# A norm run as a lagged pipeline over token tiles, and two matmul slots taken side by side at two stage starts

## The chip, the cores and the metric

The program runs on one core of one Trainium2 chip. The metric is device time in microseconds (us) of one execution, the median of several runs. The engines are TensorE (PE; its weight loads are listed as PEld), VectorE (DVE), ScalarE (ACT), GpSimd (POOL) and SyncE (SP), which issues the DMAs here. They run side by side and wait for one another by semaphores.

## The reference

512 tokens of 1024 features pass through two blocks. The first has two layers of feed-forward, a mixer and another feed-forward; it is not touched. The second block, after its input is scaled by a norm `h`, computes

```
z = modulate(rms_norm(x, pre_norm_mix), sh1, sc1) @ w_in          # 19 column tiles of 128
y = concat(rms_norm(rnn), rms_norm(att)) @ w_out                  # second output projection
x = x + (1 + g1) * rms_norm(y, post_norm_mix)
h = modulate(rms_norm(x, pre_norm_mlp), sh2, sc2)
y = square(relu(h @ w_ff1)) @ w_ff2
x = x + (1 + g2) * rms_norm(y, post_norm_mlp)
```

with `rms_norm(x, g) = x * rsqrt(mean(x*x) + 1e-6) * g` over the 1024 features of a token. The change touches the first line's first two column tiles, and the stretch from `y` to the first two column tiles of `w_ff1`.

## The kernel before, in words

All matrix products are made in three parts for precision: each operand is split into a high part (written by ACT, `w_hi`, `u_hi`) and a low part (the rest, written by DVE, `w_lo`, `u_lo`), and PE computes hi*hi, lo*hi and hi*lo (function `three`, L1026 to L1028). Weights come in slots, 128 output columns by up to 8 k tiles of 128; a ring of four slots holds them. SP loads a slot's raw weights once its place is free, ACT splits off the high part (`split_hi`, L610) and DVE the low part (`split_lo`, L1430), two slots ahead of use. `slot_mm` waits for a slot's weights, then runs 8 k tiles of three matmuls over 512 tokens into that slot's PSUM bank, `proj[slot.pos]`. The order of work on every engine is written out by hand; each engine runs its queue in program order, and semaphores with counted values (`row_sq`, `row_rms`, `row_inv` and so on) tie them.

**Input projection of the second block.** DVE and ACT make the modulated input `u` tile by tile (`shifted` at L812 to L815 on ACT, `modulated` at L1769 to L1773 on DVE); each of the 8 tiles raises `u_ready`. PE's slot 0 waits for the tile before each k step, the other slots have all of it. ACT and DVE each do "ahead(s)", the weight split of slot s+2, at the head of slot s; slot 4 needs the place of slot 0, so its split waits until slot 0 is done.

**Second output projection.** Here tokens are on the partitions: four pairs of weight slots (i = 0 to 3), and in each pair four token tiles t of 12 matmuls (`token_pair`, L1345 to L1347). Pairs 0 and 1 hold the first half of the inputs (rnn) for feature halves 0 and 1, pairs 2 and 3 the second half (att). ACT evacuates pairs 0 and 1 with the rnn scale (L945, `yr_ready`), and takes the root for the att scale into `r_att` (L948) between the two; PE waits for that root (`row_rms` 2) before tile 1 of pair 1, since its bank held the sums. ACT then scales the four token tiles of `h` (L950, `h_sized`), splits two slots (`out_ahead(2)`), squares `y` of half 0 with a row sum (L962), and splits the first two up slots (`out_ahead(3)`). DVE evacuates pair 2 with the att scale added (`normed_y`, L2020), applies the gain (`gained_y`, L2028), and makes its part of the splits.

**The norm behind it.** For each token tile t, with half 1 out of pair 3:

- DVE: `normed_y(1, t)` (L2020), `gained_y(1, t)` (L2028); `inverse_h(t-1)`: mean of squares (L2041), reciprocal of the root (L2043), a diagonal matrix with it (L2045, `h2_diag`); then the reciprocal of y's root (L2053) and the residual add in two halves (L2058, `h2_ready`).
- ACT: square of `y` half 1 with its sum (L962), root (L982); then `h_norm(t-1)`: squares of the two halves of the new `h` (L962) and the root (L975), which needs DVE's mean.

So DVE's add for tile t waits for the root of y of the same tile, and DVE's inverse of tile t-1 stands ahead of that add. Once all four diagonals are there, PE turns `h` back to features on partitions, scaled by the diagonal: 8 feature tiles m, four transposing matmuls each (L1389, `ut_done`). ACT and DVE alternate in adding shift and scale (L989, L2064), ACT writes `u_hi` (L994), DVE `u_lo` (L2068, `u_ready`). Then the feed-forward `ff` follows: 8 up slots (`slot_mm`), evacuated by DVE (L2082) and squared by ACT (L1006, L1008), and 8 down slots in token pairs. In `ff` too ACT and DVE first split slot i+2 and then wait for slot i.

```
sq_y  = lambda half, t: (row_sq, 3 * t + 3 if half and t else QT * half + t + 1)
rms_y = lambda t: (row_rms, 2 * t + 2 if t else 3)
inv_y = lambda t: (row_inv, 2 * t + 4)
```

Such lines hold the counts that a wait is for, as they follow from the order of the increments.

## Time and profile before

| what | us |
|---|---|
| median of 3 runs | 3127.89 (3127.45 to 3128.27) |
| profiled execution, its own time | 3130.95 |
| its span, first to last instruction | 3129.1 |
| PE busy in the span | 3052.0 (98%) |
| DVE, ACT, POOL busy | 1723.4, 1060.0, 291.5 |
| mean granted TensorE clock | 0.987 |

The profile is of one execution. Times in its views are us from the span's start. In a timeline a row has start, duration, engine, line, operation, output and inputs, and in brackets the idle time of the engine before it and what ended it. PE's matmuls are pipelined: a row's duration is longer than the distance to the next one's start. The granted clock is 1 at 2.4 GHz and 0.5 at 1.2 GHz.

### The profile page before, as it was taken

What the parts mean: (1) busy time and instruction counts of PE and PEld (TensorE: products, weight loads), DVE (VectorE), ACT (ScalarE), POOL (GpSimd) and SP (SyncE); (2) the same over time, 40 slices, a digit from 0 to 9 for tenths busy, and PEclk for the clock granted to TensorE, in tenths of its full rate; (3) what the DMA queues carried; (4) which work ended last, traced back from release to release, by engine and by line L of the source; (5) the groups of instructions that cost most, each with busy time, mean ns of one, the idle gap of its engine ahead of it and who ended that gap; (6) DMA issues with size and microseconds to landing.
All of it is one profiled execution on the core that took longest, in us unless ns stands there. A gap on an engine that the chain in (4) does not pass through costs nothing. (4 is left out here: it accounts for less than half of the span.)

```text
span 3129.1 us, 39351 instructions
## 1 busy us (share of the span) xinstructions
PE 3052.0 (98%) x13548; PEld 2449.2 (78%) x13548; DVE 1723.4 (55%) x2469; ACT 1060.0 (34%) x1630; POOL 291.5 (9%) x236
## 2 busy tenths in 40 slices
PE   8999999999999999999999999999999799989999
PEld 6888888778888887888878877888888575668887
DVE  6555564565654556555456365555546767453334
ACT  4222323342332235322232333232224545542223
POOL 1000200000200023000020000200003215500000
PEclk9999999999999999999999999999999898999999
DMA  4232222113323222432232212333222320012222
GB/s 185 96 136 98 88 100 90 42 53 111 141 94 141 96 84 86 152 134 101 86 103 94 69 42 74 111 141 138 98 94 81 148 72 21 34 68 95 100 94 80
DMA packets 87961, 303.13 MB, mean 97 GB/s; under 512 B 10400, under 2 KB 20768, under 8 KB 86688
## 3 DMA queue, kind: packets, MB, share of 16 engines
q1 hardware_dynamic: 87840, 301.59, 27.4%
q8 instruction: 67, 1.10, 0.1%
q14 instruction: 54, 0.44, 0.0%
HBM read 299.45 MB, written 2.10 MB: 96 GB/s over the span
## 5 line engine op out<-in xcount | busy, mean ns | idle before, releaser
L1026 PE MATMUL proj<-u_hi,w_hi 128*128 128x512 f32 x2616 | 1029.4, 394 | 27.7 <-DVE u_lo L1435 21.1
L1028 PE MATMUL proj<-u_hi,w_lo 128*128 128x512 f32 x2616 | 1020.7, 390 | 0.0
L1027 PE MATMUL proj<-u_lo,w_hi 128*128 128x512 f32 x2616 | 1020.6, 390 | 0.0
L1430 DVE TENSOR_TENSOR w_lo<-raw,w_hi 128x1024 fp32r<-128x1024 f32 (+4 forms) x575 | 657.8, 1147 | 499.6 <-ACT w_hi L610 492.3
L610 ACT ACTIVATE w_hi<-raw 128x1024 fp32r<-128x1024 f32 (+4 forms) x575 | 538.0, 948 | 356.9 <-PE proj L1028 232.2
L1026 PEld LDWEIGHTS proj<-u_hi,w_hi 128*128 128x128 f32 x2616 | 492.5, 188 | 143.0 <-DVE u_lo L1435 27.3
L1027 PEld LDWEIGHTS proj<-u_lo,w_hi 128*128 128x128 f32 x2616 | 492.9, 188 | 104.1 <-issue 3.4
L1028 PEld LDWEIGHTS proj<-u_hi,w_lo 128*128 128x128 f32 x2616 | 492.6, 188 | 103.4
L1026 PE MATMUL proj<-a_hi,w_hi 128*128 128x512 f32 x960 | 379.9, 396 | 1.6 <-DVE a_lo L1727 0.9
L1028 PE MATMUL proj<-a_hi,w_lo 128*128 128x512 f32 x960 | 374.1, 390 | 0.0
L1027 PE MATMUL proj<-a_lo,w_hi 128*128 128x512 f32 x960 | 373.8, 389 | 0.0
L1446 DVE TENSOR_TENSOR work<-proj,rs 128x512 f32<-128x512 f32 x260 | 179.3, 690 | 293.1 <-PE proj L1028 292.8
L1026 PEld LDWEIGHTS proj<-a_hi,w_hi 128*128 128x128 f32 x960 | 180.4, 188 | 41.2 <-issue 2.6
L1028 PEld LDWEIGHTS proj<-a_hi,w_lo 128*128 128x128 f32 x960 | 180.2, 188 | 38.0
L1027 PEld LDWEIGHTS proj<-a_lo,w_hi 128*128 128x128 f32 x960 | 180.4, 188 | 36.4
L652 ACT ACTIVATE a_hi<-work 128x512 f32 (+1 forms) x88 | 55.6, 632 | 441.4 <-DVE work L1501 441.4
L523 POOL TENSOR_TENSOR acc<-h 128x512 f32<-128x512 f32 x6 | 6.2, 1040 | 2097.5 <-DVE h L1519 1320.4
L1519 DVE SCALAR_TENSOR_TENSOR h<-proj,h 128x512 f32<-128x512 f32 x96 | 66.2, 690 | 165.6 <-PE proj L1028 165.5
L649 ACT ACTIVATE work<-work 128x512 f32<-128x512 f32 x88 | 55.6, 632 | 265.7 <-DVE work L1446 265.7
L1504 DVE TENSOR_TENSOR a_lo<-work,a_hi 128x512 f32 (+1 forms) x88 | 61.0, 693 | 80.9 <-ACT a_hi L652 80.9
L616 ACT ACTIVATE u_hi<-h,vec 128x512 fp32r<-128x512 f32 x48 | 34.8, 724 | 141.3 <-DVE h L1519 82.3
L528 POOL TENSOR_TENSOR acc<-acc,sq 128x512 f32<-128x512 f32 x42 | 67.5, 1608 | 3.3
(399 smaller groups left out, 2835.3 us busy)
## 6 DMA issues: line engine op xcount, KB each, us to landing
raw<-in_ffn_gu SPq DMA_DIRECT2D x174, 512.0 KB, 3.5
raw<-in_in_w SPq DMA_DIRECT2D x68, 512.0 KB, 3.4
raw<-in_ffn_dn SPq DMA_DIRECT2D x64, 512.0 KB, 3.4
raw<-in_ff SPq DMA_DIRECT2D x64, 512.0 KB, 3.5
gate<-in_ada SPq DMA_DIRECT2D x8, 3072.0 KB, 11.5
raw<-in_ffn_dn SPq DMA_DIRECT2D x32, 384.0 KB, 3.0
raw<-in_in SPq DMA_DIRECT2D x18, 512.0 KB, 3.5
raw<-in_mla_out SPq DMA_DIRECT2D x16, 512.0 KB, 3.4
```

What stands on the lines that cost most here:

```text
L528: pool.tensor_tensor(acc, acc, sq, ALU.add).then_inc(sum_ready, 1)
L610: act.activation(wt(w_hi, slot, slot.tiles), wt(raw, slot, slot.tiles), ACT.Copy)\
L616: act.activation(u_hi(m), h(m), ACT.Copy, scale=gain[:, m:m + 1]).then_inc(u_hi_ready, 1)
L649: act.activation(work(2 + q), work(q), ACT.Tanh, scale=0.5).then_inc(tanh_ready, 1)
L652: act.activation(a_hi_t[:, bass.ds((2 * it + q) * S, S)], work(8 + q), ACT.Copy)\
L1026: pe.matmul(out, w_h, x_h, start=first, stop=False)
L1027: pe.matmul(out, w_h, x_l, start=False, stop=False)
L1028: return pe.matmul(out, w_l, x_h, start=False, stop=last)
L1430: dve.tensor_tensor(wt(w_lo, slot, slot.tiles), wt(raw, slot, slot.tiles), wt(w_hi, slot, slot.tiles).bitcast(F32), ALU.subtract).then_inc ...
L1446: return dve.tensor_tensor(dst, proj[:, slot.pos, :], rs, ALU.mult)
L1504: dve.tensor_tensor(a_lo_t[:, at], work(8 + q), a_hi_t[:, at].bitcast(F32), ALU.subtract)\
L1519: dve.scalar_tensor_tensor(at, proj[:, slot.pos, :], 0.25, at, ALU.mult, ALU.add)\
```

## The change

It does four things. On ACT the scaling of `h` (L950) moves ahead of the eight evacuations. In the norm, DVE's loop over token tiles becomes one of six steps: at step t it evacuates tile t, adds tile t-1 (`added_h`) and inverts tile t-2; on ACT `h_norm` lags two tiles instead of one, and the counts are renumbered. At the input projection and at the first up slots, PE takes the first two slots side by side (`two_slots`): per k tile three matmuls of the one and three of the other, after waiting for both slots' weights. At the up slots, PE turns only four feature tiles first and the other four between the k steps.

```diff
--- before.py
+++ after.py
@@ -364,16 +364,16 @@
 
         out_done_at = lambda i, t: (y_done, (QT - 1) * i + t + 1) if t < QT - 1 else (slot_done, out_slots(i)[1].done)
         y_ready_at = lambda half, t: (slot_read, Slot(L2, B2_OUT + QT * half + t).done)
-        sq_y = lambda half, t: (row_sq, 3 * t + 3 if half and t else QT * half + t + 1)
-        sq_h = lambda half, t: (row_sq, 3 * t + half + (7 if t < QT - 1 else 6))
+        sq_y = lambda half, t: (row_sq, (t + 1, 5 + t + 2 * max(t - 2, 0))[half])
+        sq_h = lambda half, t: (row_sq, (8, 11, 13, 15)[t] + half)
         sq_f = lambda half, t: (row_sq, 4 * QT + 1 + QT * half + t)
-        rms_y = lambda t: (row_rms, 2 * t + 2 if t else 3)
-        rms_h = lambda t: (row_rms, min(2 * t + 5, 10))
+        rms_y = lambda t: (row_rms, (3, 4, 5, 7)[t])
+        rms_h = lambda t: (row_rms, (6, 8, 9, 10)[t])
         rms_f = lambda t: (row_rms, 11 + t)
         bias_h = lambda t: (row_bias, 2 + t)
         inv_mix = lambda i: (row_inv, 2 + i)
-        inv_y = lambda t: (row_inv, 2 * t + 4)
-        inv_h = lambda t: (row_inv, 2 * t + 5)
+        inv_y = lambda t: (row_inv, (4, 5, 7, 9)[t])
+        inv_h = lambda t: (row_inv, (6, 8, 10, 11)[t])
         inv_f = lambda t: (row_inv, 12 + t)
         f_ready_at = lambda t: (slot_read, last_ff(KD + 2 * t + 1).done)
         f_done_at = lambda t: ((y2_done, (QT - 1) * (FF2_GROUPS - 1) + t + 1) if t < QT - 1
@@ -936,6 +936,8 @@
                     split_hi(Slot(L2, slot.number - L2 * LAYER_STEP + AHEAD))
 
             out_ahead(0)
+            for t in range(QT):
+                act.activation(h_tok[:, t], h_tok[:, t], ACT.Copy, scale=r_h(t)).then_inc(h_sized, 1)
             act.wait_ge(*inv_mix(0))
             for i in range(2):
                 for t in range(QT):
@@ -946,8 +948,6 @@
                 if i == 0:
                     act.wait_ge(mix_stat, 2)
                     act.activation(r_att(0, QT), sc[:, 1, 0:QT], ACT.Sqrt, scale=1.0 / 512, bias=eps_t[:, 0:1]).then_inc(row_rms, 1)
-            for t in range(QT):
-                act.activation(h_tok[:, t], h_tok[:, t], ACT.Copy, scale=r_h(t)).then_inc(h_sized, 1)
             out_ahead(2)
 
             squares = [0]
@@ -980,8 +980,9 @@
                 row_square(y_tok(1, t), s_y1(t))
                 act.wait_ge(*sq_y(1, t))
                 act.activation(r_y(t), s_y1(t), ACT.Sqrt, scale=1.0 / D, bias=b_y(t)).then_inc(row_rms, 1)
-                if t:
-                    h_norm(t - 1)
+                if t >= 2:
+                    h_norm(t - 2)
+            h_norm(QT - 2)
             h_norm(QT - 1)
             for m in range(KD):
                 act.wait_ge(ut_done, m + 1)
@@ -1045,6 +1046,19 @@
 
                 pe.wait_ge(sum_ready, done)
                 pe.matmul(ot[:, :], ones[:, :], acc, start=True, stop=True).then_inc(stat_done, 1)
+
+            def two_slots(slots, operand, ready):
+
+                for slot in slots:
+                    pe.wait_ge(w_lo_ready, slot.done)
+                    pe.wait_ge(slot_read, slot.free)
+                for k in range(KD):
+                    ready(k)
+                    x_h, x_l = operand(k)
+                    for slot in slots:
+                        mm = three(proj[:, slot.pos, :], wt(w_hi, slot, 1, k), wt(w_lo, slot, 1, k), x_h, x_l, k == 0, k == KD - 1)
+                        if k == KD - 1:
+                            mm.then_inc(slot_done, 1)
 
             def first_u(n, slot, done):
 
@@ -1192,7 +1206,10 @@
             stat(8, sums_x(DEPTH))
             pe.matmul(tr[:, :], ones[:, :], sq, start=True, stop=True).then_inc(stat_done, 1)
             for s in range(IN2):
-                slot_mm(Slot(L2, s), u_of, (lambda k: pe.wait_ge(u_ready, 9 * KD + k + 1)) if s == 0 else None)
+                if s == 0:
+                    two_slots((Slot(L2, 0), Slot(L2, 1)), u_of, lambda k: pe.wait_ge(u_ready, 9 * KD + k + 1))
+                elif s > 1:
+                    slot_mm(Slot(L2, s), u_of)
                 if 5 <= s <= 8:
 
                     j = s - 5
@@ -1381,7 +1398,7 @@
                 mm = pe.matmul(proj[:, 1 + half, :], ones[:, :], gate(6 + half), start=True, stop=True)
             mm.then_inc(gain_rows, 1)
             pe.wait_ge(h2_diag, QT)
-            for m in range(KD):
+            def turn_u(m):
                 if m >= 4:
                     n = m - 4
                     pe.wait_ge(*((v_act, n // 2 + 1) if n % 2 == 0 else (v_dve, n // 2 + 1)))
@@ -1390,12 +1407,21 @@
                                    skip_group_check=True)
                 mm.then_inc(ut_done, 1)
 
+            for m in range(4):
+                turn_u(m)
+
             def ff(first_group, g, base):
                 for j in range(KD):
                     if first_group and j == 2:
                         pe.wait_ge(gain_rows, 3)
-                    slot_mm(Slot(L2, B2_FF + base + j, g, 2 * KD), u_of,
-                            (lambda k: pe.wait_ge(u_ready, 11 * KD + k + 1)) if j == 0 else None)
+                    if first_group and j == 0:
+                        def ready(k):
+                            pe.wait_ge(u_ready, 11 * KD + k + 1)
+                            if k < 4:
+                                turn_u(k + 4)
+                        two_slots((Slot(L2, B2_FF), Slot(L2, B2_FF + 1)), u_of, ready)
+                    elif not (first_group and j == 1):
+                        slot_mm(Slot(L2, B2_FF + base + j, g, 2 * KD), u_of)
                 first = FF_TILES * 2 * DEPTH + base // 2
                 for i in range(4):
                     half, q = divmod(i, 2)
@@ -2044,11 +2070,7 @@
                 dve.wait_ge(*inv_h(t))
                 dve.tensor_scalar(span(work(15), t), ident[:, :], r_h2(t), None, ALU.mult).then_inc(h2_diag, 1)
 
-            for t in range(QT):
-                normed_y(1, t)
-                gained_y(1, t)
-                if t:
-                    inverse_h(t - 1)
+            def added_h(t):
                 dve.wait_ge(*rms_y(t))
                 dve.reciprocal(r_y(t), r_y(t)).then_inc(row_inv, 1)
                 dve.wait_ge(*inv_y(t))
@@ -2057,7 +2079,15 @@
                     dve.wait_ge(y_gained, QT * half + t + 1)
                     dve.scalar_tensor_tensor(h_half(t, half), by_tile(y_gain(half, t)), r_y(t), h_half(t, half), ALU.mult, ALU.add)\
                        .then_inc(h2_ready, 1)
-            inverse_h(QT - 1)
+
+            for t in range(QT + 2):
+                if t < QT:
+                    normed_y(1, t)
+                    gained_y(1, t)
+                if 1 <= t <= QT:
+                    added_h(t - 1)
+                if t >= 2:
+                    inverse_h(t - 2)
             for m in range(KD + 1):
                 if m < KD and m % 2:
                     dve.wait_ge(ut_done, m + 1)
```

## Rows read from the trace of the kernel before

**Rows 1.** The page, parts 1 and 5: busy time; line, engine, operation.

```profile
PE 3052.0 (98%) x13548; PEld 2449.2 (78%) x13548; DVE 1723.4 (55%) x2469; ACT 1060.0 (34%) x1630; POOL 291.5 (9%) x236
...
L1430 DVE TENSOR_TENSOR w_lo<-raw,w_hi 128x1024 fp32r<-128x1024 f32 (+4 forms) x575 | 657.8, 1147 | 499.6 <-ACT w_hi L610 492.3
...
L610 ACT ACTIVATE w_hi<-raw 128x1024 fp32r<-128x1024 f32 (+4 forms) x575 | 538.0, 948 | 356.9 <-PE proj L1028 232.2
```

**Rows 2.** Timeline of PE: start, us, instruction, [idle before <- releaser].

```profile
2749.66 1.88 PE L1381 MATMUL proj<-gate,ones 128*128 128x512 f32 x4
2765.84 0.58 PE L1389 MATMUL sc<-work,h 128*128 128x128 f32 x1 [14.31 <-DVE work L2045]
```

**Rows 3.** Timeline of DVE, norm behind the second output projection.

```profile
2739.05 0.68 DVE L2028 TENSOR_TENSOR gate<-gate,ax 128x512 f32<-128x512 f32 x1
...
2739.65 0.74 DVE L2020 SCALAR_TENSOR_TENSOR gate<-proj,fold,gate 128x512 f32<-128x512 f32 x1
...
2744.41 0.74 DVE L2020 SCALAR_TENSOR_TENSOR gate<-sc,fold,gate 128x512 f32<-128x512 f32 x1
...
2757.32 0.75 DVE L2058 SCALAR_TENSOR_TENSOR h<-gate,fold,h 128x512 f32<-128x512 f32 x1
...
2758.65 0.75 DVE L2020 SCALAR_TENSOR_TENSOR gate<-ot,fold,gate 128x512 f32<-128x512 f32 x1
...
2759.43 0.69 DVE L2028 TENSOR_TENSOR work<-gate,ax 128x512 f32<-128x512 f32 x1
...
2761.12 0.15 DVE L2041 TENSOR_SCALAR fold<-fold 128x1 f32<-128x1 f32 x1 [1.00 <-ACT work L962]
...
2762.12 0.16 DVE L2043 RECIPROCAL fold<-fold 128x1 f32<-128x1 f32 x1 [0.85 <-ACT fold L975]
...
2762.71 0.75 DVE L2058 SCALAR_TENSOR_TENSOR h<-gate,fold,h 128x512 f32<-128x512 f32 x1
```

**Rows 4.** Timeline of ACT, the same stretch.

```profile
2728.68 4.26 ACT L950 ACTIVATE h<-h,fold 128x1024 f32<-128x1024 f32 x4
...
2741.06 1.99 ACT L610 ACTIVATE w_hi<-raw 128x1024 fp32r<-128x1024 f32 x2
...
2759.43 0.63 ACT L962 ACTIVATE work<-gate 128x512 f32<-128x512 f32 x1 [2.73 <-DVE gate L2020]
...
2760.18 0.29 ACT L982 ACTIVATE fold<-fold 128x1 f32<-128x1 f32 x1
...
2761.79 0.29 ACT L975 ACTIVATE fold<-fold 128x1 f32<-128x1 f32 x1
...
2764.97 0.29 ACT L975 ACTIVATE fold<-fold 128x1 f32<-128x1 f32 x1
```

**Rows 5.** Timelines of ACT and PE, first half of the output projection.

```profile
2712.65 1.82 ACT L945 ACTIVATE gate<-proj,fold 128x512 f32<-128x512 f32 x3
...
2719.73 0.39 PE L1345 MATMUL sc<-w_hi,u_hi 128*128 128x512 f32 x1
```

**Rows 6.** Stretch: us, busy PE PEld DVE ACT POOL (instructions), granted clock, DMA, GB/s.

```profile
2751.54:2765.84 14.30, 0.00 (x0) 0.00 (x1) 9.25 (x23) 6.75 (x21) 0.00 (x0) 0.68 0.00 0
...
2765.84:2786.17 20.33, 20.33 (x112) 18.42 (x113) 11.34 (x15) 11.96 (x18) 0.00 (x0) 0.89 0.07 27
```

**Rows 7.** Timeline of PE: input projection, first matmuls of slots 0, 1, 2.

```profile
2465.75 0.76 PE L1026 MATMUL proj<-u_hi,w_hi 128*128 128x512 f32 x1 [5.83 <-DVE u_lo L1773]
...
2474.85 0.40 PE L1026 MATMUL proj<-u_hi,w_hi 128*128 128x512 f32 x1
...
2480.31 0.39 PE L1026 MATMUL proj<-u_hi,w_hi 128*128 128x512 f32 x1
```

**Rows 8.** One line's instructions: min/median/max ns, first and last start.

```profile
L1773 DVE TENSOR_TENSOR u_lo<-work,u_hi x8: 683/684/692, 2464.9 to 2473.3; 128x512 fp32r<-128x512 f32 x8
```

**Rows 9.** Busy time in the two slots' stretch, columns as in rows 6.

```profile
2465.75:2480.31 14.56, 13.98 (x49) 10.03 (x49) 13.60 (x17) 12.16 (x18) 0.00 (x0) 0.85 0.10 36
```

**Rows 10.** Who DVE waited for, 2476 to 2600: us, times, longest.

```profile
DVE ax L1551 <- PE proj L1028: 19.4, 11, 3.3
```

## Prediction, made before the changed kernel was run

> **What bounds the kernel now.** I read the page first: TensorE (PE) is busy 98% of the span [rows 1], so a change pays only where PE stands still. The list of who waited for whom on PE then gives the places; near its top is a wait of 14.31 us, of the transposes at L1389 for the diagonal that VectorE writes at L2045 [rows 2]. This is the norm behind the second output projection: PE's last work ahead of it runs from 2749.66 for 1.88 us, to 2751.54, and the transposes start at 2765.84. In the two timelines of that stretch the reader is to see a chain that goes to and fro between VectorE (DVE) and ScalarE (ACT) once per token tile: DVE waits 1.00 us for ACT's squares and 0.85 us for its root [rows 3], and ACT waits 2.73 us for DVE in turn [rows 4]. Neither is full. The third place is the start of the second block's input projection: slot 0 takes 2465.75 to 2474.85, slot 1 from there to 2480.31 [rows 7]. That is 9.10 us against 5.46 us for the same 24 matmuls.
>
> **The norm, step by step (DVE and ACT).** The change lets the residual add of tile t-1 and the inverse of tile t-2 run behind the evacuation of tile t. The intervals are start to start, mostly of the last tile [rows 3, 4]. On DVE: evacuation to gain 0.78 (2758.65 to 2759.43); gain to the next instruction 0.60 (2739.05 to 2739.65); the pair of adds 1.33 (2757.32 to 2758.65); a reciprocal, a diagonal and a reciprocal together 0.59 (2762.12 to 2762.71), so 0.20 each. On ACT: a square starts as the evacuation ends (2759.43); square to root 0.75; from a root to a root of h, with its two squares between, 1.61 (2760.18 to 2761.79); a root's end to DVE 0.04.
>
> The start moves too. Scaling h (L950, 4.26 us [rows 4]) now stands before ACT's eight evacuations instead of behind them, so the weight split behind it starts at 2728.7 rather than when that is done, and DVE takes its first evacuations as PE ends them. PE's last pair of slots is 48 matmuls of 0.2275 (5.46/24), so it began at 2738.74, and the evacuation of half 0, tile 3, which began at 2739.65, can follow within 0.3 [rows 3]. ACT's last square, its weight split (before at 2741.06 [rows 4]) and DVE's split go with it. The first evacuation of half 1 moves from 2744.41 to about 2743.8.
>
> From there, in us after 2700, DVE: evacuation 0 at 43.80, gain 44.58; evacuation 1 at 45.18, gain 45.96, reciprocal 46.56, adds 46.76; evacuation 2 at 48.09, gain 48.87, reciprocal 49.47, adds 49.67, bias of h0 51.00. ACT has y's root of tile 2 at 49.63 and h0's root 1.61 later, 51.24 to 51.54. So DVE still waits there: reciprocal 51.57, diagonal, and evacuation 3 at 51.97. The same pattern gives adds of tile 2 at 53.55, h1's root 55.12 (ACT's 53.51 plus 1.61), adds of tile 3 at 56.05, and the bias of h2 at 57.38 to 57.53. There ACT waits for DVE: h2's root 57.56, h3's root 1.61 later at 59.17. From the last root to the transposes it was 0.87 (2764.97 to 2765.84), so PE starts at about 2760.04 [rows 2, 4], **5.8 us earlier**. Signals between engines that I set at nothing cost up to 0.06 on some four hops; I take **5.6**.
>
> **The moved scaling.** What is queued behind its 4.26 us on ACT are the four evacuations that began at 2712.65 and the root at L948; PE waits for that root before its second tile at 2719.73 [rows 5]. 2712.65 + 4.26 + 4 x 0.61 = 2719.35, and 0.3 for the root (that of y took 0.29 [rows 4]), 2719.65. It fits by under 0.1 us, since ACT stood idle in between. I take 0; if the cover is gone, each 0.1 us late is 0.1 us of PE, at most some 0.5. No moved step issues a DMA. SP's loads wait for weight splits; where these come later (below, by up to 3 us), the load has four slots, 4 x 5.46 us, until its use. POOL's queue is untouched.
>
> **The clock.** Over the 14.3 us of idle the mean granted clock is 0.68, over the 20.33 us behind it 0.89 [rows 6]. So it fell to 1.2 GHz some 5.1 us after PE stopped ((2 x 0.68 - 1) x 14.3), and came back to 2.4 GHz some 4.5 us after PE resumed (2 x 0.11 x 20.33). With 8.5 to 8.7 us of idle left it falls again, and the price after it, half of 4.5, stays in both kernels: 0 in the sum. Bounds: 2.2 us gained if it does not fall, about 1 us lost if it returns 2 us later. The Trainium skill ("TensorE: Matmul & The Clock Gate", Part 1) says that the gate's periods run freely and do not start with a kernel, so that the count of slow matmuls varies; the sum would not move by it, only its spread.
>
> **First two input slots side by side (PE).** The eight u_lo come from 2464.9 to 2473.3, one per 1.2 us [rows 8]. One slot's three matmuls per k tile take 0.68 at full clock and wait for the next; six take 1.36 and don't. Of 2465.75 to 2480.31 (14.56 us) the mean clock was 0.85 [rows 9], so 4.3 us were at half, worth 2.15 us. Without waits: 48 x 0.2275 + 2.15 = 13.07, a gain of **1.5**. PE now waits for slot 1's weights before slot 0 too; these were split before the norm's data came. Slot 0 now ends 3 us later, and ACT's split of slot 4 waits for that; the cover is slots 2 and 3, 10.9 us of PE. Afterwards DVE's evacuations wait for PE eleven times, 19.4 us in all [rows 10], so that stage follows PE and keeps the gain.
>
> **First two up slots side by side (PE).** Here nothing is to be gained: from the first transpose to slot 2, PE is busy 20.33 of 20.33 us [rows 6], transposes and matmuls with no wait between. The change only reorders this work: **0**. The mixing of transposes and matmuls isn't in the trace; between -0.2 (a hidden switch saved) and 0.9 (four returns at one matmul of 0.23 each), I take 0.1, since a change of bank between slots shows no extra time (24 matmuls in 5.46 with the change in it). Both slots end together, so ACT's split of slot 3 waits for slot 0's evacuation: DVE 0.75, two passes of ACT at 0.63 [rows 3, 4], the split's 0.95 on ACT and 1.15 on DVE [rows 1], 4.1 us in all, behind slot 2's 5.46. Covered.
>
> **Sum.** 5.6 + 1.5 - 0.1 = 7.0. The profiled execution took 3130.95 (its span 3129.1); it would take 3123.95. The median of the runs shown is 3127.89, 3.06 below it, and I carry the difference over: **3120.9**. A measurement can tell about 0.2%, 6.3 us, from no change.
>
> **Rivals.** (a) The lag frees only the wait for the squares, and DVE still stands 0.85 per tile for the root: 3 x 1.00 + 0.6 + 1.5 - 0.1 = 5.0, **3122.9**. For it: my own chain keeps a 0.3 us wait per tile there. Against: ACT's tile is 0.76 + 1.61 + 0.20 = 2.6, DVE's 3.5 to 3.9, so ACT is there first. (b) The input stage's 1.5 is lost again in the attention behind it, where POOL and DVE set the pace in places: 5.5, **3122.4**. Against: DVE is the one that waits [rows 10]. (c) The clock does not fall in the shorter gap, or returns sooner: 2.2 more, **3118.7**. Against: it needs a fall more than 8.5 us after PE stopped, where it took 5.1. (d) Slower: PE's clock stays at 1.2 GHz while it alternates between two banks behind the norm. That stretch, 2765.84 to 2786.17, took 20.3 us with 4.5 at half clock; all at half it is 2 x (20.3 - 2.25) = 36.1, 15.8 more, so 3120.9 + 15.8 = **3136.7**. It decides once the clock stays low 14 us longer than now, at half a microsecond each. Against: PE is as full there as in the plain order, which got its clock back. The same page of the Trainium skill (section on psum-queue depth-cycling) speaks for it: cycling through PSUM banks left PE with small gaps and a clock that went up and down. No gap shows at a change of bank between slots 0, 1 and 2 [rows 7].
>
> **How the numbers follow.** Forecast 0.54, (a) 0.18, (b) 0.13, (c) 0.10, (d) 0.05. The forecast spreads over 1.3 us either way, with the clock's return and the uncounted hops; 6.3 lies inside that, so 0.08 of its chance is "same". Faster: 0.46 + 0.10 = 0.56. Same: 0.08 + 0.18 + 0.13 = 0.39. Slower: 0.05. The range runs from (c) with 0.5 more, 3118.2, to (a) with the mixing and the scaling at their bounds, 3124.2.
>
> **What would show it.** Right: L1389's wait at 8 to 9.5 us; the last two roots of h 1.6 us apart, not 3.2 [rows 4]; input slots 0 and 1 done in 13 us; no wait ahead of up slots 0 to 3. Wrong: a wait at L1345 for L948's root, DVE waits of 0.85 for the root kept in each tile, PE waits in the attention that grew, or a clock still at half 6 us after the transposes start.

## The result, and the profile after

| | before | changed |
|---|---|---|
| median, 20 runs each on the same chip | 3129.34 (3125.92 to 3131.59) | 3124.14 (3121.14 to 3126.63) |
| ratio | 1 | 0.9984 (0.9978 to 0.9991) |
| profiled execution, its span | 3130.95, 3129.1 | 3124.53, 3122.5 |
| mean granted clock | 0.987 | 0.987 |

That is 5.2 us faster (2.8 to 6.9): real, but under 0.2%, where the forecast was 7.0 us and "faster". The time itself, 3124.14, lies at the upper end of the forecast's range (3118.2 to 3124.2). The kernel before itself came out at 3129.34 with more runs, 1.45 above the three runs shown first; of the 3.2 us by which the forecast's number is off, 1.45 are this and 1.8 the change.

The list of who PE waited for in the changed kernel has the two places of the change in new size (us in total, times, longest):

```profile
PE sc L1406 <- DVE work L2071: 8.4, 1, 8.4
PE proj L1027 <- DVE u_lo L1799: 5.8, 1, 5.8
```

L1406 is the old L1389, whose wait was 14.31 [rows 2]. L1799 is the old L1773: PE now waits for it once, ahead of the first matmul, and no more between the k tiles. The timeline of DVE in the norm answers to [rows 3]:

```profile
2742.61 0.74 DVE L2046 SCALAR_TENSOR_TENSOR gate<-sc,fold,gate 128x512 f32<-128x512 f32 x1
...
2748.30 0.16 DVE L2075 RECIPROCAL fold<-fold 128x1 f32<-128x1 f32 x1
...
2749.82 0.15 DVE L2067 TENSOR_SCALAR fold<-fold 128x1 f32<-128x1 f32 x1
2750.38 0.16 DVE L2069 RECIPROCAL fold<-fold 128x1 f32<-128x1 f32 x1 [0.41 <-ACT fold L975]
2750.58 0.29 DVE L2071 TENSOR_SCALAR work<-ident,fold 128x128 f32<-128x128 f32 x1
2750.78 0.75 DVE L2046 SCALAR_TENSOR_TENSOR gate<-ot,fold,gate 128x512 f32<-128x512 f32 x1
...
2754.26 0.16 DVE L2069 RECIPROCAL fold<-fold 128x1 f32<-128x1 f32 x1 [0.42 <-ACT fold L975]
...
2756.69 0.16 DVE L2069 RECIPROCAL fold<-fold 128x1 f32<-128x1 f32 x1 [0.36 <-ACT fold L975]
...
2758.30 0.16 DVE L2069 RECIPROCAL fold<-fold 128x1 f32<-128x1 f32 x1 [0.85 <-ACT fold L975]
2758.50 0.29 DVE L2071 TENSOR_SCALAR work<-ident,fold 128x128 f32<-128x128 f32 x1
```

The wait of 1.00 for the squares is gone, and the 0.85 for the root is left once, at the end. In between DVE stands 0.4 per tile. The prediction says 0.3, but its own times, a bias over at 51.15 and a reciprocal at 51.57, give 0.42. The timeline of ACT answers to [rows 4, 5]:

```profile
2711.49 4.25 ACT L940 ACTIVATE h<-h,fold 128x1024 f32<-128x1024 f32 x4
2715.65 2.39 ACT L947 ACTIVATE gate<-proj,fold 128x512 f32<-128x512 f32 x4
2717.92 0.26 ACT L950 ACTIVATE fold<-sc,row_stats 128x4 f32<-128x4 f32 x1
...
2756.37 0.29 ACT L975 ACTIVATE fold<-fold 128x1 f32<-128x1 f32 x1 [0.91 <-DVE fold L2067]
...
2757.98 0.30 ACT L975 ACTIVATE fold<-fold 128x1 f32<-128x1 f32 x1
```

The last two roots of `h` are 1.61 apart (3.18 before), and ACT waits for DVE once, by 0.91. The moved scaling ends at 2715.74; the four evacuations and the root stand right behind it, and the second tile of the output projection waits for none of it. Busy time and granted clock by stretch answer to [rows 6, 9]: PE's idle time, the first transpose to up slot 2, and the first two input slots:

```profile
2750.40:2758.84 8.44, 0.00 (x0) 0.00 (x0) 6.39 (x19) 5.58 (x18) 0.00 (x0) 0.72 0.00 0
2758.84:2779.67 20.83, 20.82 (x112) 18.85 (x113) 10.10 (x14) 9.97 (x15) 0.00 (x0) 0.87 0.04 9
2466.00:2479.21 13.21, 13.21 (x48) 10.71 (x49) 12.28 (x15) 9.73 (x16) 0.00 (x0) 0.82 0.12 41
```

Between the two profiled executions the change comes out stage by stage: input slots 14.56 to 13.21 (-1.35), the stretch from their end to the output projection, called the attention from here on, 224.21 to 224.14 (-0.1), the norm's gap 14.30 to 8.44 (-5.9), transposes and first up slots 20.33 to 20.83 (+0.5), and PE reached the input slots 0.25 later. Together -6.5, which is the difference of the spans (-6.6). By these two traces alone the steps of the sum look right. The 20 runs say 5.2, so the two traces are not the mean of their kernels, and the experiments look for where.

### The profile page after: what moved, and what is told of

Read it like the earlier page. It is cut to its first block and busy times, and to the rows that moved or that the text cites. A ratio compares the mean times of both kernels' runs of the same rounds, so it can differ in the third digit from the quotient of the medians.

```text
span 3122.5 us, 39352 instructions
## 1 busy us (share of the span) xinstructions
PE 3051.2 (98%) x13548; PEld 2452.0 (79%) x13548; DVE 1723.8 (55%) x2469; ACT 1060.2 (34%) x1630; POOL 291.2 (9%) x236
## 5 line engine op out<-in xcount | busy, mean ns | idle before, releaser
L616 ACT ACTIVATE u_hi<-h,vec 128x512 fp32r<-128x512 f32 x48 | 34.8, 725 | 141.2 <-DVE h L1545 82.2
```

Source lines behind the costliest of these rows:

```text
L616: act.activation(u_hi(m), h(m), ACT.Copy, scale=gain[:, m:m + 1]).then_inc(u_hi_ready, 1)
```

## Experiments

"Unread" matmuls are added ones whose result nothing uses; they write a PSUM bank that is free at that time. Times are medians; before in the four groups of runs was 3129.31, 3129.56, 3129.71 and 3129.80. Executions of one kernel lie some 4 to 6 us apart where no matmuls are added, so a median of 11 is good to about 1 us at best, and the interval on record against the kernel before is 2.8 us either way. Where less is at stake, the traces' stretches have to decide.

**1. The norm alone (e1_norm_lag), and both side by side places alone (e2_side_by_side).** The first is the changed kernel with the old order at the input and up slots, the second the kernel before with the new order there. The diff is that of e1 at the input slots; it does the same at the up slots, and e2 the reverse of both on the kernel before.

```diff
-                if s == 0:
-                    two_slots((Slot(L2, 0), Slot(L2, 1)), u_of, ...)
-                elif s > 1:
-                    slot_mm(Slot(L2, s), u_of)
+                slot_mm(Slot(L2, s), u_of, ... if s == 0 else None)
```

> Only the lagged norm with the scaling of h moved; both places side by side are undone. Theory: the wait of the transposes falls from 14.3 to 8.5 us, as in the changed kernel, the stretch from the first transpose to up slot 2 stays at 18.1 us plus half of its time at 1.2 GHz, and the time is 5 to 6 us under the kernel before, over four fifths of the whole effect. Rival, that the side by side starts bring a good part: the wait falls as well, but the time is only 2 to 3 us under before, since what is won in the norm comes back as waits of the up slots for u_lo.

> Only the two places side by side; the norm as before. Theory: input slots 0 and 1 together take 10.9 us plus half of their time at 1.2 GHz (about 13.1 instead of 14.6), the gain stands unchanged 280 us later when the output projection starts, and the up slots gain nothing (first transpose to slot 2 again 18.1 us plus half of the time at 1.2 GHz); the time is 1 to 1.5 us under before, less than these runs can tell from none. Rival, that the input stage's gain is lost in the attention: the output projection starts where it did. Rival, that the up slots matter: over 3 us in all, and a shorter stretch of transposes and slots 0 and 1.

Measured: e1 3124.68, 0.9983 (0.9974 to 0.9992); e2 3130.24, 1.0003 (0.9994 to 1.0012). What the change gives is in the norm, as far as these times can tell. The side by side places give nothing that shows, where 1 to 1.5 us were expected of e2, though e2's own trace has its input slots done in 12.99 us instead of 14.56.

**2. Unread matmuls in the norm's gap (e3_fill_norm_gap), and ahead of the input slots too (e4_fill_both_gaps).**

```diff
+            for _ in range(35):
+                pe.matmul(proj[:, 3, :], ident_r[:, :], u_hi(0), start=True, stop=True)
             pe.wait_ge(h2_diag, QT)
```
```diff
             pe.matmul(tr[:, :], ones[:, :], sq, start=True, stop=True).then_inc(stat_done, 1)
+            for _ in range(18):
+                pe.matmul(sc[:, 0, :], ident_r[:, :], a_hi(0), start=True, stop=True)
```

> The changed kernel, with 35 matmuls of 512 columns, whose result nothing reads, on PE in the wait behind the norm (into the bank of up slot 0, ahead of it). Theory, that the clock's fall in the wait costs what half of the time at 1.2 GHz after it comes to: the clock stays at 2.4 GHz, the wait's end does not move, the stretch from the first transpose to up slot 2 falls from 20.8 to about 18.1 us, the time by 2.3 to 2.8 us against the changed kernel, some 8 us under before. Rival, that ACT and DVE set the pace there once PE is quick: waits for u_lo of 1 us or more appear ahead of the first up slots, and less than 1 us is won.

> As the kernel that fills the norm's wait, and 18 such matmuls also in the wait ahead of input slots 0 and 1 (behind the two sums). Theory: the clock is at 2.4 GHz when slot 0 starts; but u_lo comes once per 1.27 us and two slots at full clock take 1.36 per k tile, so PE never waits for more than a few tenths, and the two slots take 10.9 to 11.4 us instead of 13.2; some 2 us more than with the norm's wait filled alone, about 10 us under before. Rival: the wait of PE for u_lo per k tile comes back, and slots 0 and 1 still take 13 us; then both kernels with filled waits are the same.

Measured: 3122.62, 0.9978 (0.9969 to 0.9987), and 3120.22, 0.9965 (0.9952 to 0.9979). By the medians e3 is 1.5 us below the changed kernel, less than the 2.3 to 2.8 expected, and e4 another 2.4 below e3. In e3 the gap and the stretch behind it stay at 2.4 GHz, and the stretch takes 18.40 instead of 20.83:

```profile
2752.08:2760.53 8.45, 7.98 (x36) 6.22 (x35) 6.39 (x19) 5.59 (x18) 0.00 (x0) 1.00 0.00 0
2760.53:2778.93 18.40, 18.40 (x112) 16.34 (x113) 10.03 (x14) 9.86 (x15) 0.00 (x0) 1.00 0.04 12
```

In e4 the two input slots take 11.00 at full clock:

```profile
2466.33:2477.33 11.00, 11.00 (x49) 9.09 (x49) 10.07 (x15) 9.74 (x16) 0.00 (x0) 1.00 0.00 0
```

48 matmuls of 0.2275 are 10.92. So the side by side slots wait for nothing but the clock: their length in the other traces is close to 10.92 and half of the time until the clock's return (changed kernel: return 4.76 behind the first matmul, 13.30; it took 13.21).

**3. Where the input's gain goes.** I read the stretch from the end of input slots 0 and 1 to the output projection in every trace. Where nothing is added there, its first 127.1 to 127.2 us are alike, with the clock at 1.00. Then come 64 matmuls of 31 columns (L1284 of the changed kernel), the scores against the compressed keys, and around them the clock falls. Stretches of the changed kernel (first three: waits and thin matmuls ahead of the fall, L1284 before the fall and after it):

```profile
2603.03:2606.35 3.32, 1.69 (x41) 1.32 (x40) 2.98 (x8) 2.75 (x5) 0.00 (x0) 1.00 0.27 106
2606.35:2607.29 0.94, 0.94 (x18) 0.94 (x18) 0.94 (x2) 0.94 (x3) 0.01 (x1) 1.00 0.00 0
2607.29:2612.39 5.10, 5.10 (x53) 5.10 (x52) 3.68 (x3) 0.95 (x2) 4.52 (x3) 0.50 0.01 3
...
2479.21:2606.35 127.14, 124.08 (x581) 94.84 (x579) 86.28 (x136) 53.51 (x79) 9.04 (x13) 1.00 0.23 75
2606.35:2642.65 36.30, 31.77 (x165) 19.03 (x165) 27.35 (x82) 19.98 (x65) 22.09 (x20) 0.67 0.00 1
2642.65:2703.35 60.70, 58.28 (x350) 29.14 (x349) 32.86 (x135) 31.82 (x110) 50.35 (x48) 0.94 0.00 1
```

The same three parts in e2 (side by side) and in the kernel before (plain order):

```profile
2479.54:2606.68 127.14, 124.08 (x583) 94.84 (x581) 86.51 (x136) 53.52 (x79) 9.06 (x13) 1.00 0.21 75
2606.68:2644.73 38.05, 33.25 (x165) 19.68 (x165) 27.55 (x82) 20.06 (x66) 22.25 (x20) 0.64 0.00 1
2644.73:2706.07 61.34, 58.56 (x350) 29.45 (x349) 32.72 (x133) 31.65 (x109) 50.32 (x48) 0.94 0.00 1
```
```profile
2480.31:2607.47 127.16, 124.11 (x581) 94.83 (x579) 84.95 (x134) 50.96 (x76) 9.04 (x13) 1.00 0.21 75
2607.47:2642.32 34.85, 30.11 (x165) 17.47 (x165) 27.27 (x82) 19.86 (x65) 22.09 (x20) 0.71 0.00 1
2642.32:2704.52 62.20, 59.85 (x351) 29.79 (x349) 32.85 (x135) 31.82 (x110) 50.35 (x48) 0.92 0.00 1
```

DVE, ACT and POOL are busy for nearly the same time in all; the middle part differs by 3.2 us between the last two, and its clock with it (0.64 and 0.71). So theory A was formed: the attention's length hangs on where the clock's fall lies behind the end of the input slots. It supposes that the clock's changes don't simply move with the program. Theory B is the prediction's rival (b): DVE and POOL set the pace there and absorb what PE gains. Two delays tell them apart: unread matmuls behind input slots 0 and 1, five in the changed kernel (e8_delay), ten in the norm change alone, behind slot 1 (e9_lag_delay).

```diff
+                    for _ in range(5):
+                        pe.matmul(sc[:, 1, :].rearrange("p (a b) -> p a b", a=4), ident_r[:, :],
+                                  ident_r[:, :].unsqueeze(1).to_broadcast([P, 4, P]), start=True, stop=True)
```

> The whole change with 5 unread matmuls of 512 columns (1.1 us at 2.4 GHz) behind input slots 0 and 1, which moves everything behind them against the clock's falls and does nothing else. Theory A: seen from the end of slots 0 and 1 as in the changed kernel (so with the 1.1 us in the length), the clock's first fall in the attention comes as often at about 127 to 127.5 as at 128.1 behind the later start, the part from the compressed keys to the first values is 35 to 36 us as in the two kernels whose fall came at 126.9, and the whole is 0 to 0.8 us slower than the changed kernel. Theory B (DVE and POOL set the attention's end): a delay of TensorE is absorbed, 0 to 0.3 us slower and a length that is the same with the 1.1 in it. A plain PE bound: 1.1 us slower.

> The norm change alone (input slots one after the other), with 10 unread matmuls of 512 columns (2.1 to 2.3 us) behind input slot 1, which do nothing but move everything behind them against the clock's falls. In the kernels with side by side slots the clock fell in the attention 127.8 to 128.1 us behind slots 0 and 1, in the plain ones at 126.9 or 129.7. Theory A (the attention's length hangs on that place alone): the fall comes at 127.3 to 128.2 behind the later start, in most executions the attention takes 226.0 to 226.6 us instead of 225.0, and the kernel is 2.8 to 4 us slower than the norm change alone (3124.5), 3127.3 to 3128.5. A plain bound by TensorE: 2.2 us slower, 3126.7. Theory B (VectorE and POOL set the attention's end, which absorbs what TensorE does earlier): 0 to 0.8 us slower, 3124.5 to 3125.3.

Measured: e8 3123.85, 0.9981 (0.9972 to 0.9990), against 3124.14 without: 1.1 us of useless work cost nothing that the medians show, which fits A and B alike. Its trace doesn't decide either: input slots and attention together took 239.21, where the changed kernel's two traces (the second is e15, below) have 237.35 and 239.37. e9 3129.41, 0.9998 (0.9989 to 1.0007), against 3124.68: 2.3 us of useless work cost 4.7, or 4.3 by the means (2.9 to 5.6 when the runs are resampled). B, which had 0 to 0.8 there, falls as a rule for any delay of PE, and so does a plain bound by PE (2.2). A is 0.7 short of the median: in the trace the slots with the unread matmuls took 2.30 more, the attention 1.42 more, and the clock's return behind the norm happened to come later (the stretch to up slot 2 took 21.11, in e1 19.79). The whole attention in e8, e1 and e4, one row of each:

```profile
2478.42:2703.42 225.00, 213.14 (x1093) 142.93 (x1092) 145.45 (x348) 104.18 (x250) 81.65 (x80) 0.94 0.13 43
```
```profile
2480.29:2705.27 224.98, 213.34 (x1093) 142.93 (x1092) 145.02 (x347) 102.77 (x248) 81.47 (x80) 0.94 0.12 43
```
```profile
2477.33:2702.34 225.01, 213.29 (x1093) 142.92 (x1092) 148.42 (x349) 105.19 (x251) 81.61 (x80) 0.94 0.13 45
```

Three kernels that differ at the input, with the fall at 126.8 to 126.9, agree within 0.03 us; and e9 in the plain order, with the fall at 127.6, has the long attention that e2 has:

```profile
2482.44:2708.84 226.40, 214.93 (x1093) 143.43 (x1092) 143.00 (x342) 101.80 (x247) 81.48 (x80) 0.93 0.12 42
```

**4. Is it the change's doing, or chance?** The changed kernel's first trace had a short attention. Four more kernels sampled both orders: the up slots alone on the kernel before (e13_up_only), the changed kernel with the up slots in the old order (e14_lag_input), the changed kernel and the norm alone once more (e15_changed_again, e16_lag_again). The lines are those that e13 has and e14 has not.

```diff
+                    if first_group and j == 0:
...
+                        two_slots((Slot(L2, B2_FF), Slot(L2, B2_FF + 1)), u_of, ready)
```

> The kernel before with only the first two up slots side by side. From the first transpose to up slot 2 the kernel before took 20.33 us, of which 4.56 at 1.2 GHz, which is 18.05 had the clock been at 2.4 GHz all along. Prediction's step: 18.1 to 18.3 by the same reckoning, time within 0.4 us of the kernel before. The input slots are plain here: theory A expects the attention at 224.2 to 225.0 us (clock's fall 126.2 to 127.3 or 129.5 to 130 us behind slots 0 and 1).

> The changed kernel with the up slots in their old order: the norm and the input slots alone. Theory A, the gain of the input slots goes again in the attention in most executions: slots 0 and 1 in 12.9 to 13.2 us, end of them 8.4 to 8.8 us behind the clock's return, fall 127.7 to 128.1 us behind their end, attention 226.4 to 226.6 us (224.1 where the fall is at 128.0 or later), time 3123.5 to 3124.7, no different from the norm alone (3124.5). If the gain is kept and the three long attentions were chance: 3123.0, and an attention that is as often 224.2.

> The changed kernel once more, for its trace. Its first trace had an attention of 224.14 us, three other kernels with side by side input slots had 226.5. Theory A: the fall lies again 127.7 to 128.1 us behind slots 0 and 1, and the attention takes 226.4 to 226.6 us, or 224.1 where the fall is at 128.0 or later. Chance: the fall anywhere from 126.8 to 130.

> The norm change alone once more, for its trace. Theory A: slots 0 and 1 end 9.6 to 10.3 us behind the clock's return, so that the fall lies at 126.2 to 127.0 us behind them or at 129.5 to 130, and the attention takes 224.2 to 225.0 us. Chance: as often 226.5.

Measured: e13 3131.51, 1.0005 (0.9996 to 1.0014); e14 3125.03, 0.9986 (0.9977 to 0.9995); e15 and e16 one time each, 3124.72 and 3125.41. Not all of A's numbers were met: e13's attention is 222.56, below the 224.2 to 225.0 expected, its median 1.7 above the kernel before where 0.4 was allowed, and e14's time 0.3 above its range. e15's attention was 226.47:

```profile
2476.70:2703.17 226.47, 215.06 (x1094) 143.53 (x1092) 146.84 (x349) 105.22 (x251) 81.49 (x80) 0.93 0.12 43
```

With these, in us (falls are read from stretches of half a microsecond, to about 0.1; e12 is below):

| trace | input slots 0 and 1 | their end behind the clock's return | clock's fall behind their end | attention |
|---|---|---|---|---|
| before | 14.56 | 10.31 | 129.69 | 224.21 |
| e13 | 14.53 | 10.00 | 129.95 | 222.56 |
| e16 | 14.54 | 10.27 | 129.61 | 224.95 |
| e1 | 14.52 | 9.63 | 126.90 | 224.98 |
| changed | 13.21 | 8.45 | 128.08 | 224.14 |
| e14 | 13.28 | 8.46 | 128.16 | 224.17 |
| e15 (changed) | 12.90 | 8.82 | 127.80 | 226.47 |
| e2 | 12.99 | 8.74 | 127.79 | 226.53 |
| e3 | 12.96 | 8.70 | 127.83 | 226.55 |
| e12 | 13.00 | 8.75 | 127.79 | 226.50 |

Plain order (first four): 14.54 and 224.18 in the mean, together 238.71. Side by side (six): 13.06 and 225.73, together 238.78. The single lengths scatter from 222.56 to 226.55, so the 1.55 between the means has a standard error of about 0.75. The times say the same with more runs: those of the norm change with plain input slots (e1, e16; 12 runs) average 3124.48, those with side by side slots (changed, e14, e15; 32 runs) 3124.31. That is 0.17 less, and 1.05 less to 0.74 more by resampling, so a gain of 1.5 is not kept.

Where it goes can be read off two rows of each trace: the 64 matmuls of 31 columns, and POOL's first L588, the scaling of the probabilities, which waits through DVE for what follows from them. The kernel before (these matmuls are its L1267), then the changed one:

```profile
2607.49 4.81 PE L1267 MATMUL proj<-rope_table,ax 64*128 64x31 f32 x64 [0.85 <-DVE rope_table L1903]
2622.87 12.86 POOL L588 TENSOR_SCALAR work<-work,row_stats 128x512 f32<-128x512 f32 x10 [9.64 <-DVE row_stats L1963]
```
```profile
2606.35 6.23 PE L1284 MATMUL proj<-rope_table,ax 64*128 64x31 f32 x64 [0.85 <-DVE rope_table L1929]
2623.16 12.86 POOL L588 TENSOR_SCALAR work<-work,row_stats 128x512 f32<-128x512 f32 x10 [11.07 <-DVE row_stats L1989]
```

Counted from slot 0's first matmul, the changed kernel starts the 64 matmuls 1.39 us sooner (140.35 against 141.74). But the clock falls 0.94 us into them instead of 2.5, they take 1.42 longer, and POOL starts at 157.16 against 157.12: nothing of the gain is left. So it is in the other traces. Side by side the matmuls take 6.16 to 6.54 and POOL starts 157.15 to 157.20 behind slot 0 in all six. In the plain order they take 4.51 to 4.85 in before, e13 and e16, and POOL starts at 156.75 to 157.14; e1, which met its fall just ahead of them, has 7.04 and 159.30.

Why the fall comes sooner shows in the table: its third and fourth columns add up to 136.5 or 136.6 in e1 and all six side by side traces, and to 139.9 or 140.0 in the other three. So the fall stands at one of two distances from the clock's return at the input, not at a distance from the slots' end. Side by side, PE goes without a wait from that return to the end of the two slots, so the end stands 8.4 to 8.8 behind it, and all six met the sooner fall; in the plain order DVE sets the slots' end, 14.52 to 14.56 behind the first matmul whatever the clock does, and three of four met the later one. That the fall and not the order of slots is what costs, e4 and e11 (below) show, which are one program up to here: with the fall 126.9 behind the slots the 64 matmuls took 7.04 and POOL started at 155.77, with the fall at 129.8 they took 4.67 and POOL started at 153.37.

Behind POOL's start the attention takes 80.2 to 80.3 us (e1, e13; changed, e14), 81.65 (before) or 82.2 to 82.4 (e16; e15, e2, e3, e12). Both orders have the short and the long one. The long one goes with a later fall, some 168 us behind slot 0's first matmul (at 2634.6 in e2), that lasts 6.8 us; in the short one and in before it lasts 3.4, or is missing (e1). This second part makes 2.0 of the 2.3 us between the changed kernel's two traces. So theory A in its bare form, that the length hangs on the place of the first fall alone, doesn't hold: before and e16 have it 0.1 apart and differ by 0.7. That more side by side traces have the long one (four of six, against one of four) is not shown to be the change's doing.

**5. The moved scaling (e12_scale_back).** The changed kernel with L940 behind the eight evacuations again.

> The whole change with the scaling of h in its old place behind the eight evacuations. If the moved scaling brings DVE's first evacuations forward as the prediction worked out, the transposes wait 9.0 to 9.2 us instead of 8.45, and the time is 0.6 us more (3124.7), which is inside what the timing can tell. If it does nothing: 8.45 us again. If the moved scaling costs: 0.1 to 0.5 us less, and the root ahead of the second tile of the output projection comes earlier.

Measured 3124.87, 0.9983 (0.9974 to 0.9993). The wait is 9.11 instead of 8.45, as worked out; 0.66 of the norm's gain is the moved scaling:

```profile
2760.14 3.78 PE L1406 MATMUL sc<-work,h 128*128 128x128 f32 x16 [9.11 <-DVE work L2071]
```

**6. Unread matmuls in the attention.** They stand ahead of its waits and between L1284's matmuls in e5_lag_fill_attention (norm alone), e6_both_fill_attention (changed) and e7_fill_all (with e4's two), in its last two steps alone in e10_fill_tail (changed) and e11_fill_three (with e4's two). Each is of this form, with `n` from 1 to 8:

```diff
+                    for _ in range(n):
+                        pe.matmul(ot[:, :].rearrange("p (a b) -> p a b", a=4), ident_r[:, :],
+                                  ident_r[:, :].unsqueeze(1).to_broadcast([P, 4, P]), start=True, stop=True)
                 pe.wait_ge(p2_ready, 4 * g + i + 1)
```

> The norm change alone, with unread matmuls of 512 columns put where TensorE works thinly in the attention (3 and 4 ahead of its two waits behind the compressed keys, one per four score matmuls of the compressed branch, 10 and then 2 per group of transposes in the first steps, 2 per group in the last two), so that the clock stays at 2.4 GHz there. From the end of input slots 0 and 1 to the output projection it was 225.0 us in the norm change alone. Theory A (the length of the attention hangs on when the clock falls and returns in it): no fall at 2603 to 2640 and at 2688 to 2705, length 217 to 222, time 3117 to 3122. If the unread matmuls don't hold the clock, or stand on the path themselves: length 226 to 229, time 3126 to 3129.

> The whole change, with the same unread matmuls in the attention. It is to be held against the norm change alone with them. Theory A (the side by side input slots gain 1.3 to 1.5, and what the attention does with it is a matter of where the clock's falls land): with the clock held, both have the same length of the attention within 0.3 us, and this one is faster by 1.0 to 1.6 us. Theory B (the attention is paced by VectorE and POOL, and gives the gain back whatever the clock does): the attention is 1.0 to 1.5 us longer here, and the two times agree within 0.4 us.

> The whole change with all three fillings: ahead of the input slots, in the attention, in the norm's gap. The two fillings without the attention's took 3120.2. Theory A: 3 to 6 us less, 3114 to 3117, no stretch at 1.2 GHz behind the input slots. Theory B: the attention takes back what the others gain, 3119 to 3122.

> The whole change with 16 unread matmuls in the attention's last two steps alone, ahead of the transposes that wait for POOL. With them the part from the last pair of values to the output projection took 6.4 us, without 8.7 to 10.2. Theory A: it is 6.4 here too, with no fall of the clock at 2690 to 2703, and the kernel takes 2.3 to 3.6 us less than the changed one, 3120.5 to 3121.8. If the unread matmuls delay the transposes by as much as the clock gives: no difference, 3124.

> The whole change with unread matmuls ahead of the input slots, in the attention's last two steps and in the norm's gap, but none at the attention's start (the three fillings with those took 3119.7). Theory A: the attention takes 221 to 223 us, all together 3116 to 3118.5. If the tail's filling gives nothing: 3120.

Measured: e5 3124.55, e6 3124.61, e7 3119.67 (0.9965), e10 3121.68 (0.9977, 0.9968 to 0.9986), e11 3116.51 (0.9961, 0.9948 to 0.9975). In e5 and e6 the clock fell once in the attention, at 2613.7 for 6.8 us and at 2609.4 for 10.2 us; the other falls went, and the mean clock there is 0.98 instead of 0.93 to 0.94. Still e5's attention took 224.04 (224.98 in e1), where A had 217 to 222, so that holding the clock most of the time gained little; the added matmuls stand in PE's own way, but how much that costs wasn't measured apart. e6's attention took 225.57, 1.53 longer, where its slots were done 1.67 sooner, and the times agree within 0.06 us. These are B's numbers, not A's. The clock has its part in it even so: behind slot 0's first matmul the fall came at 144.0 in e6 and 147.8 in e5, the return at 154.3 and 154.6, so the kernel that arrived sooner spent 3.4 us more at half clock, worth 1.7, and POOL started at 161.2 and 161.3. e7 missed A's range and lies in B's; the clock fell in it at 2609.4, and in its trace also within the input slots, which took 12.58 in spite of the filling ahead of them. At the attention's end the unread matmuls work: 6.4 us from the last values to the output projection, 8.7 to 10.2 without. But in e10's trace the first of them waited 1.25 us for its bank, the clock fell at 2692, and they delayed the last values by 2.4, so that this trace gained only 0.6. e11 is the fastest version, 7.6 us below the changed kernel's median and 13 below its own group's before; the attention of its trace took 220.99, and the clock fell in it too, at 2604.7.

## Why the prediction was right or wrong

**The norm** was right in mechanism and size. Forecast: PE starts 5.8 us earlier, 5.6 taken; the gap went from 14.30 to 8.44 in the changed kernel and to 8.44 or 8.45 in all others with the lag and the moved scaling. The last two roots 1.61 apart, the first evacuation of half 1 some 7.7 us ahead of the end of PE's last matmuls (7.8), DVE waiting some 0.3 for each root (0.4): near what was worked out. e1, the norm alone, is 4.6 us faster (2.5 to 8.1), which holds the 5.6. Rival (a), with 0.85 left per tile, falls by the rows, though its gain of 5.0 is the nearest of all to the 5.2 measured: that nearness is luck.

**The moved scaling** at 0 on PE's path was right; its use, the earlier start, is the 0.66 that e12 shows.

**The input slots: here the prediction failed.** The step's first half, "a gain of 1.5", is 1.48 over the traces. Its second half, "that stage follows PE and keeps the gain", argued from DVE's eleven waits for PE [rows 10], holds for 127 us and no further. The view stopped at 2600, and the stretch that counts begins at 2603. There the gain is given back: the clock's fall comes sooner behind the slots' end, the 64 matmuls of 31 columns take 6.2 to 6.5 us instead of 4.5 to 4.9, and POOL starts where it did, 157.15 to 157.20 behind slot 0 against 157.12 before. By outcome this is rival (b), at 3122.4. Its mechanism, POOL and DVE setting the pace, is not what takes the gain, as that is gone before POOL starts and a delay of PE was not absorbed (e9); but e6 and e7 came out at the numbers of theory B, so by times alone the two would not have been told apart there. Taken out, the sum is about 5.5, against 5.2 measured.

**The clock at 0 in the sum** was right behind the norm and wrong in the attention. The prediction cited the Trainium skill ("TensorE: Matmul & The Clock Gate", Part 1) for periods that run freely and concluded that only the spread moves. The runs agree with the page: behind the norm the return came 3.1 to 6.2 us after the first transpose, with the long gap and the short one alike. There the price of the fall did not follow the change. In the attention it did, and the conclusion was wrong: the fall stands 136.5 or 139.9 us behind the clock's return at the input, so a kernel that gets there 1.5 us sooner meets it at another place of its work. Rival (c) didn't come by itself; e3 made it by hand and gained 2.4 in that stretch of the trace, near the 2.2 forecast, and 1.5 by the medians.

**The up slots** at 0.1 lost were about right. The stretch less half its slow time is 18.01 to 18.07 in the plain traces (before, e1, e14, e16) and 18.09 to 18.41 side by side (changed, e2, e3, e4, e12, e13, e15): less than 0.1 to 0.4 lost. e13's time can't tell it. Rival (d) falls: the clock returned 5.46 us after the first transpose while PE alternated between banks. The section on psum-queue depth-cycling of the same page of the Trainium skill tells of small gaps of PE between groups of matmuls; here they stood back to back (20.82 busy of 20.83).

**The number's base** cost another 1.45: three runs that lay low in a spread of 5.7 us.

Left open: what makes the later fall in the attention last 3.4 us or 6.8, which goes with some 2 us in either order, and whether the change has a part in it. The stage means rest on four and six traces. That a clock held through the whole attention keeps the input's gain wasn't shown, as no filling held it throughout.

## What to carry to other kernels

A microsecond gained for an engine whose clock falls at later places can't be counted until those places are read: follow the gain, stage by stage, to the next fall of the granted clock, and compare several traces, since one may be a lucky one. A delay of useless work is a cheap test: where it costs clearly less than itself, or twice itself as in e9, the stage does not simply follow the engine, and its rows have to be read. Where a chain of small steps goes to and fro between two engines, work it out start to start with the later tile's work moved ahead of the wait: that part of the forecast came out within 0.3 us (5.6 taken, 5.86 measured in the gap).

## What the runs showed of the hardware that I had not expected

The clock fell while PE was busy without a gap: 5.10 of 5.10 us behind the fall and 0.94 of 0.94 ahead of it, on matmuls of 31 columns, after 3.32 us in which PE was busy for 1.69. Unread matmuls of 512 columns, one per eight of these, didn't prevent it (e6: a fall 3.8 us into them), though with the fillings of e5 and e6 the attention had one fall, of 6.8 or 10.2 us, instead of three of 27 us in all in e1 and 31 in the changed kernel. In the empty gap of the norm, 35 unread matmuls held it at 2.4 GHz throughout. Where the clock fell in the attention, it did so 136.5 or 139.9 us behind its return at the input in all ten traces of the table. And executions of one kernel differ by 4 to 6 us, those of e3, whose clock is held behind the norm, by 2.5.
